# One-hots of the expert gates: from VectorE, ScalarE, GpSimd and PSUM to VectorE and SBUF alone

## What was changed

The weights (third row of the transposed choices) are copied once into `weight_hl`, a tile of the fp32r type; one subtraction leaves the low half in the third row of `pair_t`. For each token VectorE then writes three 128-wide one-hots straight to SBUF: first key (one scalar operand), second key times high weight, and second key times low weight (two scalar operands each), so twelve instructions a quad. The three rings of one-hots are three quads deep, VectorE works two quads ahead, and the banks 0 to 2 join the ring of the products, which has six banks instead of three.

```diff
--- before.py
+++ after.py
@@ -36,6 +36,7 @@
 EARLY = 20
 SPILLED = EARLY - AHEAD
 QUADS = SEQ // 4
+HOTS = 3
 
 HEADS2, W2 = 8, 512
 EPS2, LN_EPS = 1e-6, 1e-5
@@ -263,14 +264,15 @@
         small_at = {n: place(n, 61440 + 512 * k, [PHEADS, TOPK], U32 if n in ("pos", "pos_a", "pos_b") else F32)
                     for k, n in enumerate(names)}
         gate_sum = place("gate_sum", 61440 + 512 * len(names), [2, PHEADS])
-        pair_t = place("pair_t", 79424, [3, SEQ])
+        pair_t = place("pair_t", 77824, [3, SEQ])
+        weight_hl = place("weight_hl", 83968, [SEQ], F32R)
         spill = nc.dram_tensor("spilled_hidden", [SPILLED, P, J * SEQ], F32, kind="Internal").ap()
         gates = nc.dram_tensor("expert_gates", [GATE_CHUNKS, KEYS, KEYS, GATE_T], F32, kind="Internal").ap()
 
         staged = [place(f"staged_{n}", 24576 + n * 16384, [KEYS, GATE_T])[:, :, :] for n in range(2)]
         hot_i, hot_high, hot_low = (
-            [place(f"{name}_{n}", 57344 + (k + n) * 2048, [4, KEYS], F32R)[:, :, :] for n in range(depth)]
-            for name, k, depth in (("hot_i", 0, 4), ("hot_j_high", 4, 3), ("hot_j_low", 7, 3)))
+            [place(f"{name}_{n}", 57344 + (k + n) * 2048, [4, KEYS], F32R)[:, :, :] for n in range(HOTS)]
+            for name, k in (("hot_i", 0), ("hot_j_high", HOTS), ("hot_j_low", 2 * HOTS)))
         gate_in = [place(f"gate_in_{n}", 24576 + n * 8192, [GATE_CHUNKS, J * GATE_T])[:, :, :] for n in range(2)]
         weight = [(place(f"weight_high_{n}", 40960 + n * 16384, [J, SEQ], F32R),
                    place(f"weight_low_{n}", 40960 + n * 16384 + 8192, [J, SEQ], F32R)) for n in range(2)]
@@ -363,7 +365,7 @@
         def tensor_program(pe):
             T = pe.do
             freed = [None] * 8
-            rings = {"all": [0, 8, 0], "attn": [0, 6, 0], "fill": [6, 2, 0], "out": [3, 3, 0], "hidden": [6, 2, 0]}
+            rings = {"all": [0, 8, 0], "attn": [0, 6, 0], "fill": [6, 2, 0], "out": [0, 6, 0], "hidden": [6, 2, 0]}
             taken = [0]
 
             def claim(ring, job, freed_by):
@@ -674,15 +676,10 @@
             steps, stepped = (s for g, j in hots_early for s in hidden_steps(g, j, "hidden")), 0
             for _ in range(2 * CHUNKS):
                 next(steps)
-            for b in range(3):
-                led.homes["hot_bank", b] = freed[b]
-                freed[b] = ("hot_low", QUADS - 3 + (b - QUADS) % 3)
             for quad in range(QUADS):
-                hi, hh, hl = hot_i[quad % 4], hot_high[quad % 3], hot_low[quad % 3]
+                hi, hh, hl = hot_i[quad % HOTS], hot_high[quad % HOTS], hot_low[quad % HOTS]
                 bank = claim("out", ("gates", quad), ("staged", quad))
-                pe.wait_ge(*at("hot_i", quad))
-                pe.wait_ge(*at("hot_i_last", quad))
-                pe.wait_ge(*at("hot_low", quad))
+                pe.wait_ge(*at("hots", quad))
                 for k in range(4):
                     o = bank[:, k * P:(k + 1) * P]
                     T.matmul(o, hi[:, k, :], hh[:, k, :], start=True, stop=False)
@@ -1069,9 +1066,11 @@
             def turn_choices(tile):
                 for _ in range(LATE_BANKS):
                     expert_gelu(*left.pop(0))
-                A.activation(pair_t[:, :, tile * P:(tile + 1) * P],
-                             filled("pair", tile)[:, 0:3 * P].rearrange("p (k t) -> p k t", k=3), ACT.Copy).then_inc(
-                    *up("pair_t", "pair_t", tile))
+                own = slice(tile * P, (tile + 1) * P)
+                bank = filled("pair", tile)
+                A.activation(pair_t[:, :, own], bank[:, 0:3 * P].rearrange("p (k t) -> p k t", k=3), ACT.Copy).then_inc(
+                    *up("pair_t"))
+                A.activation(weight_hl[:, own], bank[:, 2 * P:3 * P], ACT.Copy).then_inc(*up("pair_t", "pair_t", tile))
 
             for tile in range(TILES):
                 if tile:
@@ -1085,14 +1084,6 @@
 
 
 
-            def hots_high(quad):
-                if quad < QUADS:
-                    act.wait_ge(*at("hot_j", quad))
-                    if quad >= 3:
-                        act.wait_ge(*at("gates", quad - 3))
-                    A.activation(hot_high[quad % 3], banks[quad % 3].rearrange("p (t j) -> p t j", t=4), ACT.Copy).then_inc(
-                        *up("hot_high", "hot_high", quad))
-
             def hidden_steps():
                 for g, j in hots_early:
                     for _ in range(CHUNKS - 1):
@@ -1101,12 +1092,9 @@
                     yield
 
             steps, stepped = hidden_steps(), 0
-            hots_high(0)
-            hots_high(1)
             for _ in range(2 * CHUNKS):
                 next(steps)
             for quad in range(QUADS):
-                hots_high(quad + 2)
                 chunk, t0 = divmod(4 * quad, GATE_T)
                 stage = staged[chunk % 2]
                 bank = filled("gates", quad)
@@ -1663,32 +1651,26 @@
 
 
 
+            dve.wait_ge(*at("pair_t", TILES - 1))
+            dve.wait_ge(*now("choices"))
+            V.tensor_tensor(pair_t[:, 2, :], pair_t[:, 2, :], weight_hl[:, :].bitcast(F32), ALU.subtract).then_inc(
+                *up("choices"))
+            dve.wait_ge(*now("choices"))
+
             def one_hots(quad):
                 if quad >= QUADS:
                     return
-                tok = 4 * quad
-                dve.wait_ge(*at("pair_t", TILES - 1))
-                dve.wait_ge(*now("choices"))
-                if quad >= 4:
-                    dve.wait_ge(*at("gates", quad - 4))
-                V.tensor_scalar(hot_i[quad % 4][:, 3, :], table("iota"), pair_t[:, 0, tok + 3:tok + 4], None,
-                                ALU.is_equal).then_inc(*up("hot_i_last", "hot_i_last", quad))
-                bank = banks[quad % 3]
-                if quad >= 3:
-                    dve.wait_ge(*at("hot_low", quad - 3))
-                else:
-                    dve.wait_ge(*at(*led.homes.get(("hot_bank", quad % 3), ("small_in",))))
+                if quad >= HOTS:
+                    dve.wait_ge(*at("gates", quad - HOTS))
+                n = quad % HOTS
                 for k in range(4):
-                    done = V.tensor_scalar(bank[:, k * P:(k + 1) * P], table("iota"), pair_t[:, 1, tok + k:tok + k + 1],
-                                           pair_t[:, 2, tok + k:tok + k + 1], ALU.is_equal, ALU.mult)
-                done.then_inc(*up("hot_j", "hot_j", quad))
-
-            def hots_low(quad):
-                if quad < QUADS:
-                    dve.wait_ge(*at("hot_high", quad))
-                    V.tensor_tensor(hot_low[quad % 3], banks[quad % 3].rearrange("p (t j) -> p t j", t=4),
-                                    hot_high[quad % 3].bitcast(F32), ALU.subtract).then_inc(
-                        *up("hot_low", "hot_low", quad))
+                    tok = 4 * quad + k
+                    i, j, low = (pair_t[:, row, tok:tok + 1] for row in range(3))
+                    V.tensor_scalar(hot_i[n][:, k, :], table("iota"), i, None, ALU.is_equal)
+                    V.tensor_scalar(hot_high[n][:, k, :], table("iota"), j, weight_hl[:, tok:tok + 1].bitcast(F32),
+                                    ALU.is_equal, ALU.mult)
+                    done = V.tensor_scalar(hot_low[n][:, k, :], table("iota"), j, low, ALU.is_equal, ALU.mult)
+                done.then_inc(*up("hots", "hots", quad))
 
             def hidden_steps():
                 for g, j in hots_early:
@@ -1701,14 +1683,10 @@
             steps, stepped = hidden_steps(), 0
             one_hots(0)
             one_hots(1)
-            hots_low(0)
-            one_hots(2)
-            hots_low(1)
             for _ in range(2 * CHUNKS):
                 next(steps)
             for quad in range(QUADS):
-                one_hots(quad + 3)
-                hots_low(quad + 2)
+                one_hots(quad + 2)
                 while stepped < (quad + 1) * hot_steps // QUADS:
                     next(steps)
                     stepped += 1
@@ -2072,18 +2050,6 @@
             for _ in range(CAND_BANKS * TILES // 2):
                 split_next()
 
-            def one_hots(quad):
-                if quad >= QUADS:
-                    return
-                tok = 4 * quad
-                pool.wait_ge(*at("pair_t", TILES - 1))
-                if quad >= 4:
-                    pool.wait_ge(*at("gates", quad - 4))
-                for k in range(3):
-                    done = G.tensor_scalar(hot_i[quad % 4][:, k, :], table("iota"), pair_t[:, 0, tok + k:tok + k + 1],
-                                           None, ALU.is_equal)
-                done.then_inc(*up("hot_i", "hot_i", quad))
-
             def hidden_steps():
                 for g, j in hots_early:
                     for _ in range(CHUNKS - 1):
@@ -2093,13 +2059,9 @@
                     yield
 
             steps, stepped = hidden_steps(), 0
-            one_hots(0)
-            one_hots(1)
-            one_hots(2)
```

(1 more changed line is left out.)

## The program it belongs to

```python
PEER_HEADS = 8
N_KEYS = 128
PEER_TOPK = 16
...
def peer(xn, w_query, sub_keys, u_tab, v_tab):
    ...
        q = (xc @ w_query).reshape(c, PEER_HEADS, 2, D_HALF)
        sc = jnp.einsum('chpd,hpkd->chpk', q, sub_keys).astype(jnp.float32)
        sv, si = lax.top_k(sc, PEER_TOPK)
        cand = (sv[:, :, 0, :, None] + sv[:, :, 1, None, :]).reshape(c, PEER_HEADS, PEER_TOPK * PEER_TOPK)
        cidx = (si[:, :, 0, :, None] * N_KEYS + si[:, :, 1, None, :]).reshape(c, PEER_HEADS, PEER_TOPK * PEER_TOPK)
        fv, fi = lax.top_k(cand, PEER_TOPK)
        idx = jnp.take_along_axis(cidx, fi, axis=-1)
        g = jax.nn.softmax(fv, axis=-1)
        u = u_tab[idx]
        a = jax.nn.gelu(jnp.einsum('chkd,cd->chk', u, xc).astype(jnp.float32), approximate=False)
        vv = v_tab[idx]
        return jnp.einsum('chk,chkd->cd', (g * a).astype(vv.dtype), vv)
```

## Where the time went without the edit

| what | value |
|---|---|
| time, median of 3 runs | 2787.29 us (2784.05 to 2790.87) |
| the profiled execution: its time, its span | 2785.23 us, 2783.4 us |
| busy over the span: PE, PEld, DVE, ACT, POOL | 94%, 77%, 58%, 37%, 32% |
| one-hots on DVE: first and last start | 744.2 us, 1111.1 us |
| busy in 745 to 1112 us (367 us): PE, DVE, ACT, POOL | 333.9, 315.0, 252.9, 290.6 us |
| granted TensorE clock in that stretch | 0.94 to 0.97; 1.00 in the 45 us before and the 28 us after |
| POOL hot_i L2083 in the stretch | 384 times, 659 ns each |
| POOL low L2027, half an item, in the stretch | 18 times, 2399 ns each |
| DVE score<-bank,tables L1449 (reads PSUM), 128x512 and 128x256 | 683 and 421 ns each |
| DVE low L1372, half an item, in the stretch | 18 times, 2584 ns each; DVE waits 48.6 us before them for ACT high L870 |
| PE waits for DVE in the stretch | 33.1 us, 18 times, for hot_j_low L1689 |

### Its profile

The page is one execution under the profiler, slowest core; times in us unless marked ns, Lnnn a source line. Parts: engine busy times, 40 slices in busy tenths (PEclk is TensorE's granted clock), DMA queues, the critical chain, the costliest instruction groups (busy, mean ns, idle before and its releaser), DMA issues.

```text
span 2783.4 us, 30632 instructions
## 1 busy us (share of the span) xinstructions
PE 2618.9 (94%) x12036; PEld 2148.4 (77%) x12036; DVE 1619.2 (58%) x2812; ACT 1030.4 (37%) x1394; POOL 884.8 (32%) x648
## 2 busy tenths in 40 slices
PE   6989999989998998999999999999998977899998
PEld 5647877878887777888888888888886755688887
DVE  4564457998688888445445555555666265533234
ACT  3453333323376676322222222222224243422232
POOL 3002334334578777222222222222223111322221
PEclk9999999999999999999999999999999977899999
DMA  4102323233344344543434443444532210222321
GB/s 157 46 16 85 116 91 106 76 121 145 143 167 182 152 168 166 170 147 136 151 137 138 158 143 136 144 161 156 190 136 91 91 61 8 81 94 93 104 91 61
DMA packets 106654, 335.06 MB, mean 120 GB/s; under 512 B 5264, under 2 KB 70928, under 8 KB 72976
## 3 DMA queue, kind: packets, MB, share of 16 engines
q1 hardware_dynamic: 31536, 225.46, 22.8%
q10 hardware_dynamic: 74976, 107.65, 10.6%
HBM read 279.61 MB, written 53.48 MB: 120 GB/s over the span
## 4 chain that ended last, share of the span: by engine, by line
PE 82%; DVE 13%; ACT 3%; issue 1%; POOL 0%; DMA 0%; ACTq 0%; DVEq 0%
PE bank L380 25%; PE bank L381 25%; PE bank L382 25%; DVE low L1372 2%; ACT high L870 2%; PE bank L689 2%; PE bank L688 2%; DVE top_i L1583 1%; PE bank L534 1%; DVE key_score L1585 1%; DVE top_i L1589 1%; DVE bank L1682 1%; PE bank L402 1%; DVE top_v L1587 1%; PE bank L785 1%
## 5 line engine op out<-in xcount | busy, mean ns | idle before, releaser
L2027 POOL TENSOR_TENSOR low<-raw,high 128x1024 fp32r<-128x1024 f32 (+1 forms) x211 | 569.9, 2702 | 1646.7 <-ACT high L870 1646.7
L1372 DVE TENSOR_TENSOR low<-raw,high 128x1024 fp32r<-128x1024 f32 x185 | 481.9, 2607 | 882.0 <-ACT high L870 882.0
L870 ACT ACTIVATE high<-raw 128x1024 fp32r<-128x1024 f32 (+1 forms) x396 | 420.6, 1108 | 893.3 <-PE bank L382 892.2
L380 PE MATMUL bank<-xt_high,high 128*128 128x512 f32 x1736 | 699.4, 403 | 14.0 <-POOL xt_low L2034 14.0
L381 PE MATMUL bank<-xt_low,high 128*128 128x512 f32 x1736 | 685.7, 395 | 0.0
L382 PE MATMUL bank<-xt_high,low 128*128 128x512 f32 x1736 | 685.4, 395 | 0.0
L380 PEld LDWEIGHTS bank<-xt_high,high 128*128 128x128 f32 x1736 | 332.3, 191 | 91.5 <-issue 28.2
L380 PE MATMUL bank<-high,weight_high 128*128 128x512 f32 x1024 | 398.4, 389 | 0.8 <-DVE weight_low L1733 0.8
L382 PE MATMUL bank<-high,weight_low 128*128 128x512 f32 x1024 | 398.4, 389 | 0.0
L381 PE MATMUL bank<-low,weight_high 128*128 128x512 f32 x1024 | 398.3, 389 | 0.0
L382 PEld LDWEIGHTS bank<-xt_high,low 128*128 128x128 f32 x1736 | 331.4, 191 | 71.8
(11 more groups left out here) (231 smaller groups left out, 2923.1 us busy)
## 6 DMA issues: line engine op xcount, KB each, us to landing
raw<-in_weights SPq DMA_DIRECT2D x83, 1024.0 KB, 4.7
raw<-in_u_tiles SPq DMA_DIRECT2D x64, 1024.0 KB, 4.8
raw<-in_v_experts SPq DMA_DIRECT2D x64, 1024.0 KB, 4.7
expert_gates<-staged ACTq DMA_DIRECT2D x16, 2048.0 KB, 6.3
gate_in<-expert_gates ACTq DMA_DIRECT2D x32, 1024.0 KB, 6.4
spilled_hidden<-hidden ACTq DMA_DIRECT2D x17, 1024.0 KB, 4.0
hidden<-spilled_hidden ACTq DMA_DIRECT2D x17, 1024.0 KB, 6.4
resid<-in_x SPq DMA_DIRECT2D x4, 512.0 KB, 6.3
```

What stands on the lines that cost most here:

```text
L380: T.matmul(o, l[0], r[0], start=first, stop=False)
L870: A.activation(split_items[n % SPLIT][0][:, part], raw_items[n % RAW][:, part], ACT.Copy).then_inc(*up("item_high", "item_high", n, k))
L1372: V.tensor_tensor(low[:, part], raw_items[n % RAW][:, part], high[:, part].bitcast(F32), ALU.subtract).then_inc(*up("low_dve", "low_dve", n))
L2027: G.tensor_tensor(low[:, part], raw_items[n % RAW][:, part], high[:, part].bitcast(F32), ALU.subtract).then_inc(*up("low_pool", "low_pool" ...
```

## Timing with the edit

New time over old: 1.021, so slower.

The kernel after takes 2845.33 us (median of 4 runs, 2842.04 to 2847.91), the kernel before 2786.01 us (4 runs, 2784.05 to 2790.87): 59.3 us more, a ratio of 1.021 with a 95% interval of 1.019 to 1.0229. The profiled executions have spans of 2840.3 and 2783.4 us, 56.9 us apart.

A forecast was written before the change was run, and what follows sets the result against it. VectorE was taken to set the pace between 744 and 1112 us. Terms 95 - 40 + 43 - 20 gave 78 us at most, cut to about 45 us more: 2832 us, range 2795 to 2870.

The forecast's parts named there:

- its sum: In the one-hot stage: 95 more work, 40 less idle, 43 of holds, 20 less of splits, 78 us at most.
- The price of an instruction: VectorE's one-hots: 0.20 us with one scalar operand, 0.25 with two, 2.8 us a quad against 2.06, 95 us more work.
- two slopes: VectorE instructions: 128 more elements cost 67 ns in SBUF, half of 262 ns with a PSUM operand; leaving PSUM saves about 65 ns.
- The holds: VectorE's SBUF one-hots cannot run beside GpSimd's subtraction: eighteen half items of 2.4 us, up to 43 us.
- The idle time: VectorE's idle time before the 18 splits: about 40 of 48.6 us goes, as VectorE falls behind.
- VectorE's splits: VectorE's own split then runs alone, shorter by more than 1 us each, some 20 us back.
- the last discount: From 78 us at most to about 45 us more: only part of holds met, scalar operands perhaps cheaper.
- The way to the other side: In the stage, every SBUF one-hot takes 0.20 us, holds small, TensorE's 334 us bind: near 2755 us; faster 0.10.

## Looking back

### Why the prediction was right, and where its sum was off

The main cause: the change gives all one-hots to the engine that already set the pace of the stage. A quad of four tokens costs VectorE 2.84 us instead of 2.05 (2.10 on average over the stage): 95 us more of one-hots for 128 quads, in a stage where VectorE had only 54 us of idle time. VectorE is then busy for 423.1 of 423.2 us and waits for no other engine. The kernel went from 2786.0 to 2845.3 us.

- **The price of an instruction** was right. The forecast derived 0.20 us for a one-hot with one scalar operand and 0.25 us for one with two, written to SBUF, and 95 us more of work; the trace shows 0.197 and 0.255, and 95 us. Leaving PSUM saved only 0.06 of 0.31 us for a one-hot of 128 elements with two scalar operands. The forecast took this from two slopes, 67 ns for 128 more elements in SBUF and 131 ns with an operand in PSUM. The second row is of an instruction with two tensor inputs, so PSUM is not shown as its cause, but the size came true. By the section "The perf-mode tier table (the rule you actually need)" of the page "VectorE: DVE Perf Modes" in the Trainium skill, fp32 `tensor_scalar` from SBUF to SBUF has a 2× mode and any operand in PSUM caps fp32 at 1×; the trace agrees as far as the saving goes (0.314 us into PSUM, 0.255 into SBUF). Per quad, the PSUM way cost VectorE four one-hots and one subtraction of 0.60 us, 1.85 us; the SBUF way costs eight one-hots, 2.05 us. With the second scalar operand taken away, which leaves the gate weights out, the same twelve instructions take 0.197 us each and the kernel 2801.4 us.
- **The holds** were right in kind and size. The forecast read from one 3.35 us one-hot that an SBUF one-hot cannot run beside GpSimd's subtraction, and put it at up to 43 us for 18 half items. Measured are 39 us. With GpSimd's part cut from 1024 to 64 columns and the rest given to VectorE, no one-hot takes over 0.51 us and the kernel takes 2825.9 us, 19.4 less, although VectorE splits 18 us longer. The page "SBUF — State Buffer", "Who interferes with whom", in the Trainium skill says that a VectorE instruction in a 2-port mode (which it gives `tensor_scalar`) and a GpSimd instruction exclude each other for the whole length of the one that issued first. For GpSimd's two-input subtractions the traces agree (2.48 us instead of 0.27). For GpSimd's one-input one-hots they do not: with three of four first-key one-hots on GpSimd, 0.60 us each, VectorE's one-hots beside them took 0.20 to 0.39 us to the next start, at most 0.13 more than usual, and all of this came to 21 us of 382.
- **The idle time** was undersized: 40 us of 48.6 were forecast to go; all 48.6 went, and some 5 us of other waits (53.6 us in all). VectorE's splits gave back 25 us (18 x 1.37), where 20 were forecast.
- **The step that was off** is the last discount. The sum gave 78 us "at most", and the forecast cut it to 45 because only part of the holds might be met and the scalar operands might be cheaper. Neither was so: all 18 holds were met, and the second scalar operand cost its 0.06 us. Term by term the stage came to 95 more of one-hots, 36 more of holds (39 less the 3 us of the first one-hot before), 25 less of splits and 54 less of idle time: 52, against 52.9 measured in the stage and 59.3 for the kernel. So the sum itself was 26 us too high (14 of idle time, 7 of holds, 5 of splits), and the discount of 33 us, which no row supported, stood in for these errors. That the forecast time of 2832 us was only 13 us low is in this part luck; the direction and the terms are not.
- **The way to the other side** that was named (all one-hots at 0.20 us, 2755 us) did not happen, and would not have led there: with 0.197 us for each the kernel took 2801.4 us. VectorE then has spare time, but reaches 11 of 18 splits before ScalarE's high half is there, waits 20.8 us, and subtracts beside GpSimd at over 2 us again.
- **Neither the move out of PSUM nor the rings explain it alone.** The first-key one-hots moved to VectorE in the kernel before, with its rings and PSUM banks as they were, cost 28.7 us; the second-key part alone, with three first-key ones left on GpSimd, 16.3 us. Together they cost 59.3, more than the sum of 45: extra work falls partly into VectorE's idle time, and that can be used up only once. A three-deep ring with the work of before was not tried, but the trace of the kernel after leaves no room for it as a cause: in the stage VectorE never waits for a free ring buffer, nor for anything else.

### What to carry to other kernels

Before moving work to an engine, add up its instructions for one turn of the loop, each with its fixed cost, and compare with the idle time it has there; relief of engines that nobody waits for (here 247 us of GpSimd's and 61 us of ScalarE's) counts for nothing. Idle time in front of a wait is a real but small reserve: here it hid the first 54 us of new work, and part of it came back as idle time when work was taken away. When many short one-input VectorE instructions work from SBUF to SBUF, look at what GpSimd runs with two inputs in the same stretch, since each such instruction held VectorE for its whole length here (2.5 us). Count each of these holds once: either a one-hot meets it, or VectorE's own two-input instruction does.

### What the runs showed of the hardware that was not expected

- GpSimd's two-input subtractions hold VectorE's SBUF one-hots until they end, for up to 2.5 us. GpSimd's one-input one-hots (128x128, 0.60 us each) hold them for some 0.06 us, and nearly only those that start within 0.15 us of the start of a GpSimd one-hot (248 of 250, against 45 of 514 later in one and none of 187 with GpSimd idle).
- A one-hot of 128 elements in SBUF takes 0.197 us to the next start with one scalar operand and 0.255 us with two.
- Two subtractions of half an item, VectorE's 0.9 us behind GpSimd's, take 2.58 and 2.40 us, and VectorE's ends 1.08 us after GpSimd's; VectorE's alone takes 1.21 us. These times fit a later one that waits for the earlier one, and not two that both run slower. It works the other way too: in the kernel before, the GpSimd one-hot that starts beside the rest of VectorE's subtraction takes 1.57 to 1.59 us instead of 0.60, all 18 times.
